# Issue order in a hybrid attention block: gate input at another place, first attention steps later, norm by pairs, sums and sigmoid ends one step later

### Which function is being tuned?

```python
def rmsnorm(h, gain):
    hf = hf * lax.rsqrt(jnp.mean(hf * hf, axis=-1, keepdims=True) + EPS)
    return (hf * gain.astype(jnp.float32)).astype(h.dtype)

def mixer_block(h, w_in, w_gate_up, b_gate, gla_norm, w_branch_gla, w_branch_sb, w_out):
    z = h @ w_in
    (gq, gk, gv, g_lr, g_out, sq, sk, sv, gate_a, gate_b) = split_cols(z, IN_SPLITS)
    log_a = jax.nn.log_sigmoid((g_lr @ w_gate_up + b_gate).astype(jnp.float32)) / GATE_TAU
    o_a = gla_chunked(...)
    o_a = rmsnorm(o_a, gla_norm) * jax.nn.silu(g_out)
    y_a = o_a @ w_branch_gla
    o_b = stick_breaking_attention(heads(sq), heads(sk), heads(sv))
    y_b = o_b @ w_branch_sb
    y = jax.nn.sigmoid(gate_a) * y_a + jax.nn.sigmoid(gate_b) * y_b
    return y @ w_out

    u = rmsnorm(h, norm_mix_pre[i])
    m = mixer_block(u, ...)
    h = h + rmsnorm(m, norm_mix_post[i])
    u = rmsnorm(h, norm_mlp_pre[i])
    f = jnp.square(jax.nn.relu(u @ w_mlp_up[i])) @ w_mlp_down[i]
    h = h + rmsnorm(f, norm_mlp_post[i])
    e = p[i] @ w_ple_proj[i]
    g = jax.nn.sigmoid(rmsnorm(h, norm_ple[i]) @ w_ple_gate[i])
    h = h + g * e
```

### What does the change do?

The tile `glrT1` (input of the gate's low-rank product) moves from area C to area B. The model's cost of the stores and loads of keys and values rises to 6.0, from the default 0.5 and from 0.4. In `norm_pass` the chunks go by pairs: two scalings, then two additions with the pair sum between them. In `square_acc` the addition of a square to the sum is issued at the next call (or at `rstd_g`), and the end of the last gate's sigmoid is issued after the output of the chunk before.

```diff
@@ -390,7 +390,7 @@
         yT = carve("C", "yT", 0, [128, 16, 512], BF16)
         u2 = carve("C", "u2", 0, [128, 16, 512], BF16)
         sp_tok = carve("C", "sp_tok", 0, [128, 4, 512], F32)
-        glrT1 = carve("C", "glrT1", 8, [32, 512], F32)
+        glrT1 = carve("B", "glrT1", 28, [32, 512], F32)
         eb = [carve("C", "eb%d" % i, 8 + 2 * i, [128, 512], F32) for i in range(2)]
         enb = [carve("C", "enb%d" % i, 12 + 2 * i, [128, 512], F32) for i in range(2)]
         kst = carve("C", "kst", 0, [128, 8, 512], BF16)
@@ -518,21 +518,30 @@
                 sp_dma(b[:], src, list(reads), [(b, None)], cost=1.5)
                 return b
 
-            acc_state = {"n": 0}
+            acc_state = {"n": 0, "late": []}
             norm_state = {"on": False}
 
+            def flush(k=None):
+
+                for it in [x for x in acc_state["late"] if k is None or x[1] == k]:
+                    acc_state["late"].remove(it)
+                    ac, h = it
+                    dve(lambda ac=ac, h=h: nc.vector.tensor_tensor(out=ac[:], in0=ac[:], in1=sqt[:, h * 512:(h + 1) * 512], op=ALU.add), [(ac, None), (sqt, h)], [(ac, None)])
+
             def square_acc(ac, first, src, sreads):
+
+                flush()
                 if first:
                     act(ac[:], src, AF.Square, sreads, [(ac, None)])
                 else:
                     k = acc_state["n"] % 2
                     acc_state["n"] += 1
-                    t = sqt[:, k * 512:(k + 1) * 512]
-                    act(t, src, AF.Square, sreads, [(sqt, k)])
-                    dve(lambda: nc.vector.tensor_tensor(out=ac[:], in0=ac[:], in1=t, op=ALU.add), [(ac, None), (sqt, k)], [(ac, None)])
+                    act(sqt[:, k * 512:(k + 1) * 512], src, AF.Square, sreads, [(sqt, k)])
+                    acc_state["late"].append((ac, k))
 
             def rstd_g(ac, r):
 
+                flush()
                 bk = bank()
                 yield ([(ac, None), (onesf, None)], [(bk, None)])
                 P.add("pe", lambda: nc.tensor.matmul(bk[:], onesf[:], ac[:], start=True, stop=True), reads=[(ac, None), (onesf, None)], writes=[(bk, None)], cost=4 * MM)
@@ -540,12 +549,17 @@
                 release(bk)
                 act(r[:], r[:], AF.Exp, [(r, None)], [(r, None)], scale=-0.5)
 
-            def sigmoid(t, src, sreads):
+            def sigmoid(t, src, sreads, split=False):
 
                 act(t[:], src, AF.Exp, sreads, [(t, None)], scale=-1.0)
-                dve(lambda: nc.vector.tensor_scalar(out=t[:], in0=t[:], scalar1=1e18, scalar2=1.0, op0=ALU.min, op1=ALU.add), [(t, None)], [(t, None)], cost=0.42)
-                act(t[:], t[:], AF.Ln, [(t, None)], [(t, None)])
-                act(t[:], t[:], AF.Exp, [(t, None)], [(t, None)], scale=-1.0)
+
+                def end():
+                    dve(lambda: nc.vector.tensor_scalar(out=t[:], in0=t[:], scalar1=1e18, scalar2=1.0, op0=ALU.min, op1=ALU.add), [(t, None)], [(t, None)], cost=0.42)
+                    act(t[:], t[:], AF.Ln, [(t, None)], [(t, None)])
+                    act(t[:], t[:], AF.Exp, [(t, None)], [(t, None)], scale=-1.0)
+                if split:
+                    return end
+                end()
 
             def prep_g(tile, dst, t, bufs=None):
 
@@ -774,7 +788,7 @@
                         yield from fm(pn, i * 128, K16, urhs, ukey, bk)
                         dve(lambda h=h, bk=bk: nc.vector.tensor_tensor(out=kst[:, h, :], in0=bk[:], in1=R[:], op=ALU.mult), [(bk, None), (R, None)], [(kst, h)])
                         release(bk)
-                        sp_dma(kcache[J, h, :, :, t, :], kst[:, h, :].rearrange("p (a c) -> p a c", a=2), [(kst, h)], [(kcb, (J, t, h))])
+                        sp_dma(kcache[J, h, :, :, t, :], kst[:, h, :].rearrange("p (a c) -> p a c", a=2), [(kst, h)], [(kcb, (J, t, h))], cost=6.0)
                         aux.step()
                     close(pn)
                 for half in range(2):
@@ -786,7 +800,7 @@
                         evac(vst[:, half, blk, :], bk[:], [(bk, None), (RC, None)], [(vst, (half, blk))], scale=RC[:, blk:blk + 1])
                         release(bk)
                         sp_dma(vcache[J, half * 4:(half + 1) * 4, :, blk // 2, t, blk % 2, :].rearrange("h p c -> p h c"),
-                               vst[:, half, blk, :].rearrange("p (h c) -> p h c", h=4), [(vst, (half, blk))], [(vcb, (J, t, half, blk))])
+                               vst[:, half, blk, :].rearrange("p (h c) -> p h c", h=4), [(vst, (half, blk))], [(vcb, (J, t, half, blk))], cost=6.0)
                         aux.step()
                     close(pa)
                     close(pb)
@@ -888,9 +902,9 @@
                     h, n = seq[i]
                     Jk, hb = halves[n]
                     sl = i % 2
-                    sp_dma(Kt[lane][sl][:, :, :], kcache[Jk, h, :, hb, :, :], [(kcb, (Jk, 0, h)), (kcb, (Jk, 1, h))], [(Kt[lane][sl], None)], cost=0.4)
+                    sp_dma(Kt[lane][sl][:, :, :], kcache[Jk, h, :, hb, :, :], [(kcb, (Jk, 0, h)), (kcb, (Jk, 1, h))], [(Kt[lane][sl], None)], cost=6.0)
                     sp_dma(Vt[lane][sl][:, :, :, :], vcache[Jk, h, :, hb, :, :, :], [(vcb, (Jk, t, h // 4, 2 * hb + b)) for t in range(2) for b in range(2)],
-                           [(Vt[lane][sl], None)], cost=0.4)
+                           [(Vt[lane][sl], None)], cost=6.0)
 
                 kv_load(0)
                 prev = None
@@ -979,32 +993,36 @@
                 def pair_mm(p):
                     P.add("pe", lambda: nc.tensor.matmul(sb_[:], onesf[:], acc[0][:], start=(p == 0), stop=(p == 7)), reads=[(acc[0], None), (onesf, None)], writes=[(sb_, None)], cost=4 * MM)
 
-                for c in range(16):
-                    t = tiles[c]
-                    ap, ab = addend(c)
-                    dve(lambda c=c, t=t: nc.vector.scalar_tensor_tensor(out=t[:], in0=t[:], scalar=gains[:, g_in + c:g_in + c + 1], in1=rb[0][:], op0=ALU.mult, op1=ALU.mult),
-                        [(t, None), (gains, None), (rb[0], None)], [(t, None)])
-                    dve(lambda t=t, ap=ap: nc.vector.tensor_tensor(out=t[:], in0=t[:], in1=ap, op=ALU.add), [(t, None), (ab, None)], [(t, None)])
-                    act(u2[:, c, :], t[:], AF.Copy, [(t, None), (gains, None)], [(u2, c)], scale=gains[:, g_out + c:g_out + c + 1])
-                    if c % 2 == 0 and c:
-                        pair_add()
-                    if c % 2:
-                        act(sqt[:], pairs[c // 2][:], AF.Square, [(pairs[c // 2], None)], [(sqt, None)], cost=1.04)
-                    each(c)
-                    reads = [(u2, c)] + [(pans[n // 2][1], None) for n in range(0, len(held), 2)]
-                    writes = [(bk, None) for bk in held]
-                    pans_t = {k: v[1] for k, v in pans.items()}
-                    yield (reads, writes)
-
-                    def f(c=c):
-                        last = None
-                        for n, bk in enumerate(held):
-                            o = c * 256 + (n % 2) * 128
-                            last = nc.tensor.matmul(bk[:], pans_t[n // 2][:, o:o + 128], u2[:, c, :], start=(c == 0), stop=(c == 15))
-                        return last
-                    P.add("pe", f, reads=reads, writes=writes, cost=len(held) * MM)
-                    if c % 2 == 0 and c:
-                        pair_mm(c // 2 - 1)
+                pans_t = {k: v[1] for k, v in pans.items()}
+
+                def f(c):
+                    last = None
+                    for n, bk in enumerate(held):
+                        o = c * 256 + (n % 2) * 128
+                        last = nc.tensor.matmul(bk[:], pans_t[n // 2][:, o:o + 128], u2[:, c, :], start=(c == 0), stop=(c == 15))
+                    return last
+
+                for p in range(8):
+                    for c in (2 * p, 2 * p + 1):
+                        t = tiles[c]
+                        dve(lambda c=c, t=t: nc.vector.scalar_tensor_tensor(out=t[:], in0=t[:], scalar=gains[:, g_in + c:g_in + c + 1], in1=rb[0][:], op0=ALU.mult, op1=ALU.mult),
+                            [(t, None), (gains, None), (rb[0], None)], [(t, None)])
+                    for c in (2 * p, 2 * p + 1):
+                        t = tiles[c]
+                        ap, ab = addend(c)
+                        if c % 2 and p:
+                            pair_add()
+                        dve(lambda t=t, ap=ap: nc.vector.tensor_tensor(out=t[:], in0=t[:], in1=ap, op=ALU.add), [(t, None), (ab, None)], [(t, None)])
+                        act(u2[:, c, :], t[:], AF.Copy, [(t, None), (gains, None)], [(u2, c)], scale=gains[:, g_out + c:g_out + c + 1])
+                    act(sqt[:], pairs[p][:], AF.Square, [(pairs[p], None)], [(sqt, None)], cost=1.04)
+                    for c in (2 * p, 2 * p + 1):
+                        each(c)
+                        reads = [(u2, c)] + [(pans[n // 2][1], None) for n in range(0, len(held), 2)]
```

(8 more changed lines are left out.)

### Where does the old version spend its time?

How to read it: one execution, slowest core, us unless ns; L and a number is a source line. 1 busy time by engine, 2 the same in 40 slices (tenths; PEclk the granted TensorE clock), 3 DMA queues, 4 the chain that set the end, 5 groups by cost and what they waited for, 6 DMA issues and landing times.

```text
span 5160.8 us, 68675 instructions; the slowest of 8 cores (5091.9 to 5160.8 us)
## 1 busy us (share of the span) xinstructions
PE 4792.8 (93%) x22368; PEld 2170.9 (42%) x22368; DVE 1736.2 (34%) x3114; ACT 2022.9 (39%) x3697; POOL 486.8 (9%) x744
## 2 busy tenths in 40 slices
PE   7899989999997898989999889899899998999997
PEld 3344444444442444444444334444344443434443
DVE  3343233332235233333222532333422234341225
ACT  2316315443235122645444532175654556331014
POOL 0000001100001000110000110011000001200001
PEclk9899999999999999999999999999999998999999
DMA  9887777978897777786778687778677785989995
GB/s 184 156 142 156 126 144 140 179 145 144 147 169 153 144 130 145 137 167 138 144 137 164 147 163 136 142 132 165 137 137 137 138 166 114 152 180 161 153 170 124
DMA packets 224825, 767.20 MB, mean 149 GB/s; under 512 B 54592, under 2 KB 112320, under 8 KB 147680
## 3 DMA queue, kind: packets, MB, share of 16 engines
q0 software_dynamic: 83520, 601.04, 67.9%
q1 hardware_dynamic: 140960, 161.77, 10.9%
HBM read 1312.34 MB, written 51.38 MB: 264 GB/s over the span
## 4 chain that ended last, share of the span: by engine, by line
PE 77%; DMA 9%; ACT 5%; DVE 5%; issue 3%; SPq 0%; DVEq 0%; ACTq 0%; POOL 0%; POOLq 0%
PE ps L485 65%; DMA areaW<-kcache 5%; DMA xst<-xs 3%; PE ps L936 2%; PE ps L915 2%; PE ps L938 2%; PE ps L950 2%; ACT sqt L467 1%; ACT areaB L467 1%; DMA vcache<-areaC 1%; ACT areaC L467 1%; DVE acc L977 1%; ACT areaW L467 1%; PE ps L694 1%; ACT areaS L467 1%
## 5 line engine op out<-in xcount | busy, mean ns | idle before, releaser
L485 PE MATMUL ps<-areaC,ring 128*128 128x512 bf16 x5600 | 1300.5, 382 | 22.5 <-DVE areaB L1125 22.5
L485 PE MATMUL ps<-areaS,ring 128*128 128x512 bf16 x5312 | 1212.9, 382 | 14.2 <-DVE areaS L708 14.1
L485 PE MATMUL ps<-areaB,ring 128*128 128x512 bf16 x4672 | 1056.7, 380 | 6.2 <-DVE areaC L775 6.2
L467 ACT ACTIVATE areaW<-ps 128x512 bf16<-128x512 f32 (+7 forms) x1328 | 667.9, 525 | 750.9 <-PE ps L917 199.7
L467 ACT ACTIVATE areaB<-areaB 128x512 f32<-128x512 f32 (+1 forms) x832 | 521.6, 629 | 1026.4 <-DVE areaB L1076 639.1
L485 PEld LDWEIGHTS ps<-areaC,ring 128*128 128x128 bf16 x5600 | 546.6, 98 | 671.4 <-issue 52.6
L485 PEld LDWEIGHTS ps<-areaS,ring 128*128 128x128 bf16 x5312 | 520.3, 98 | 630.4 <-issue 35.5
L485 PEld LDWEIGHTS ps<-areaB,ring 128*128 128x128 bf16 x4672 | 456.8, 98 | 554.5 <-issue 12.1
L467 ACT ACTIVATE areaW<-areaW 128x512 bf16<-128x512 f32 (+4 forms) x656 | 372.0, 567 | 77.5 <-ACT areaW L467 2.3
L944 DVE TENSOR_TENSOR areaW<-areaW 128x512 bf16<-128x512 bf16 (+3 forms) x608 | 233.1, 396 | 407.7 <-PE ps L938 344.2
L1076 DVE SCALAR_TENSOR_TENSOR areaB<-ps,rb 128x512 f32<-128x512 f32 x256 | 175.7, 691 | 569.0 <-PE ps L485 525.6
(11 more groups left out here) (132 smaller groups left out, 3098.3 us busy)
## 6 DMA issues: line engine op xcount, KB each, us to landing
ring<-w_up POOLq DMA_DIRECT2D x128, 1024.0 KB, 10.2
ring<-w_dn POOLq DMA_DIRECT2D x128, 1024.0 KB, 10.1
ring<-w_gv POOLq DMA_DIRECT2D x32, 1024.0 KB, 11.6
ring<-w_sk POOLq DMA_DIRECT2D x32, 1024.0 KB, 12.0
ring<-w_sv POOLq DMA_DIRECT2D x32, 1024.0 KB, 9.7
ring<-w_ga POOLq DMA_DIRECT2D x32, 1024.0 KB, 8.9
ring<-w_gb POOLq DMA_DIRECT2D x32, 1024.0 KB, 10.0
ring<-w_br POOLq DMA_DIRECT2D x32, 1024.0 KB, 10.4
```

What stands on the lines that cost most here:

```text
L467: P.add("act", lambda: nc.scalar.activation(out=out, in_=in_, func=func, **kw), reads=reads, writes=writes, cost=cost)
L485: last = nc.tensor.matmul(o, l, r, start=(start and i == 0), stop=(stop and i == len(items) - 1))
```

### What were the times without the change?

| what | value |
|---|---|
| time, median of 3 runs | 5320.58 us (5157.64 to 5569.16) |
| the profiled execution's own time | 5161.93 us |
| its span (slowest core, core 4) | 5160.8 us |
| spans of the eight cores | 5091.9 to 5160.8 us |
| granted TensorE clock, mean of core 4 | 0.970 |
| TensorE matmul busy | 4792.8 us (93%) |
| VectorE busy | 1736.2 us (34%) |
| ScalarE busy | 2022.9 us (39%) |
| GpSimd busy | 486.8 us (9%) |

### Faster or slower?

About level: a run takes 0.38% less time than it did.

| what | before | after |
|---|---|---|
| time, median of 20 runs each | 5245.61 us (5155.49 to 5913.4) | 5148.49 us (5128.09 to 5938.24) |
| ratio after to before, 95% interval | | 0.9962 (0.9951 to 0.9973) |
| profiled execution, its span | 5161.93 us, 5160.8 us | 5141.03 us, 5139.8 us |
| spans of the eight cores | 5091.9 to 5160.8 us | 5059.5 to 5139.8 us |
| granted clock of the slowest core | 0.970 (core 4) | 0.972 (core 6) |

Some executions of either kernel ran with one die or both at a lower granted clock and took 3 to 15% longer; the ratio is that of the others, and the medians are not to be compared. The gain is 0.38%, about 20 us of 5,162, where 114 us were forecast.

A forecast was written before the change was run, and what follows sets the result against it. TensorE was taken to set the end, busy 4,793 of 5,161 us, leaving 368 us idle to win. Five terms summed to 126 us; less a tenth, 5,162 - 114 = 5,048 us, range 4,985 to 5,150.

The forecast's parts named there:

- Norm passes: In the norm passes' chunk loop, going by pairs covers VectorE's wait for the square and hand-offs: 26 us won.
- First attention steps: At 12 TensorE waits for keys (71 us), higher store and load costs put other matrix work there: 55 us won.
- Gate input: TensorE's 28 us of waits in 4 places, behind stores of values in area C, mostly go in area B: 25 us.
- Sigmoid ends: Of TensorE's 26 us of waits on L1125, some 15 us go.
- Sums: TensorE's 51 us wait at L538 ends with the last square and sum in any case, so only 5 us won.
- The feared slower case: Later attention steps pile up before the join, where little matrix work covers their chain: some 5,280 us; slower given 0.05.

### Why was the prediction wrong: two of its five terms had no ground?

The direction was right, the size was not: 114 us were forecast, about 20 us came (ratio 0.9962), short of the 2% that was called likeliest. The time lies inside the stated range, near its slow end, but not because the sum behind it held: the two largest of its five terms failed.

**The main cause.** Some 94 of the 114 us did not come, and two terms account for that. The higher costs left every engine's list as it was, so the 55 us counted for the first attention steps had nothing to come from. And the norm pass by pairs, counted as 26 us won, lengthened TensorE's waits for chunks by 17 us (85.0 to 102.1 us, mean of the cores), because its pair sum has to wait for TensorE's product of the sum before. What gained were the gate input, which took away 25 us of TensorE's waits, and the later end of the sigmoid with the later sums, 20 us. The pairs gave back about half of the gain in time: with the old chunk loop put back into the changed kernel the time was 0.9927 of before instead of 0.9962.

**Norm passes: forecast 26 us won, 17 us lost.** The step that failed is "by pairs these are covered": the wait for the square and the hand-offs were counted as gone, and nothing was asked about what the new place of the pair sum would wait for. It does cover the square (that wait of VectorE fell from 36.9 to 2.1 us). But the buffer it writes has a reader, TensorE's product of the sum before, and the same edit moved that product behind the products of both chunks. VectorE waits for that instead, 86.5 us, and everything behind it in its list waits too: a pair takes 4.25 us instead of 4.08, and in each pass the way from the first pair sum to the second 5.7 us instead of 4.3. With a second buffer for the sum the wait for TensorE is all but gone (0.2 us), a pair takes 3.23 us, TensorE's waits for chunks are 45.4 us, and the time was 0.9843 of before (0.9818 to 0.9868). The idea of pairs was right and worth more than forecast; one buffer turned it round.

**First attention steps: forecast 55 us, nothing came.** The step that failed is "the order puts other matrix work there". It wasn't asked whether the model that orders the matrix work, with the new costs, would see a wait at all. It doesn't: 26 us of other products lie between the load and the first step anyway, more than the 16.6 us that it now assumes for a store and the load behind it, so these costs changed nothing: with the four of them set back, the changed kernel is the same program, instruction by instruction. The wait for keys fell by 9 us in the profiles (65.0 to 56.4), but that is scatter: in three other kernels, whose first attention step stands behind the same number of matmuls, it was 45.9, 50.4 and 59.3 us. With the first loads of the changed kernel modelled as 52 us, 84 to 96 more matmuls stand ahead of the first steps; the wait was 8.3 us, and the time was 0.9859 of before (0.9829 to 0.9889). The price of the wait was read rightly; the lever didn't reach it.

**Gate input: forecast 25 us, 24.7 us of waits went.** Area C holds the values that are still on their way to DRAM; before, VectorE waited for their stores at its first write of the tile:

```profile
DVE areaC L640 <- DMA vcache<-areaC: 61.2, 4, 17.6
```

In area B nothing is pending there, and the wait is gone.

**Sigmoid ends: forecast 15 us, 20 us of waits went, half of it by another part.** With only the gate input and the sigmoid's end changed, 10 us went (26.3 to 16.0); the later sums, which keep VectorE from standing behind ScalarE's squares, took another 9 (16.0 to 7.1).

**Sums: forecast 5 us, about nothing.** VectorE's wait for squares at the additions all but vanished, before and after:

```profile
DVE acc L532 <- ACT sqt L467: 270.0, 176, 15.4
```

```profile
DVE acc L529 <- ACT sqt L467: 3.4, 12, 0.7
```

TensorE got none of that, apart from the 9 us just named: VectorE was idle there while TensorE had work. What came back is 9 us at the product that needs the finished sum (44.1 to 53.5 us, 15 times instead of 10 to 12). That the last addition is now issued only when that product is would explain it, but that was not tried, and the size scatters: 48.6 to 55.3 us in the four kernels with the later sums, 45.8 us with the gate input and the sigmoid's end alone. In attention TensorE waited 7 us more for the weights ahead of their product with V (3.1 to 10.4 us); this came with the gate and sigmoid parts (10.5 us with these alone), and why is left open.

**The feared slower case**, attention piling up before the join, did not come, not even where its first steps really stood 18 to 21 us of TensorE's work later (84 to 96 matmuls, time 0.9859 of before).

### What carries over to other kernels?

When an instruction is moved up in an in-order list, look not only at what it reads but at who still reads the buffer it writes, and where that reader now stands: a ring through three engines is found by following one buffer for one turn, and a second buffer opens it. When the change is a number in a model that orders the work, compare the two orders before counting any gain. And a long wait of an engine that is idle a good part of the time is no gain in itself: here 267 us less of it on VectorE took 9 us from one of TensorE's waits and came with 9 us more in another.

### What did the runs show of the hardware?

A load of 128 KB at a tile's start took up to 41 us to land, where the 160 loads of keys of that core took 6.2 us in the median; the 1 MB panels of weights beside it took about 16 us. Transfers of core 4 after the change, 343 to 385 us (queue: packets, MB, share of the 16 engines' time; then line, queue, count, size, median time to landing):

```profile
q0 software_dynamic: 840, 6.10, 87.5%
q1 hardware_dynamic: 1894, 1.58, 13.9%
...
ring<-w_gv POOLq DMA_DIRECT2D x3, 1024.0 KB, 16.5
```

The panels' queue moved 6.10 MB in 840 packets, 7.3 KB each; the queue of the loads 1.58 MB in 1,894, 0.83 KB each, with the packets of the values' stores and of x among them. The same view for 348 to 378 us, in which both queues had work:

```profile
q0 software_dynamic: 667, 4.81, 96.1%
q1 hardware_dynamic: 668, 0.28, 5.5%
```

and, of the loads' queue, for 343 to 368 us:

```profile
q1 hardware_dynamic: 489, 0.12, 3.6%
```

The Trainium skill, "DMA: Bandwidth & Descriptors", section "Queues, rings and completion order", says that an engine takes turns between its queues packet by packet. The trace agrees: 667 packets of one queue went beside 668 of the other, though a packet of the panels' queue was some 17 times larger as a mean (4.81 against 0.28 MB). And up to 368 us the loads' queue carried nothing but small packets, 0.25 KB each, which is the size of the pieces (128 values of 2 bytes) of the values' stores that were issued just ahead of the loads. So a first load stood some 25 us behind stores whose small packets each took a turn with a large packet of a panel. This is read from the packets of the trace; no run took the stores out of the way.

VectorE's rows of 0.68 to 0.69 us follow each other at 0.60 to 0.61 us where nothing waits (1038.60, 1039.21, 1039.81 in the pass after the change): a sum of the rows' lengths overstates what the engine needs. With two buffers for the pair sum the five instructions of a pair have 3.47 us in their rows and took 3.23 us.
